# Sigmoids of the recurrence and merge gates from tanh, one root for two items, casts on GpSimd, the scan over its own factor

**Profiler page.** One profiled execution on the slowest core, in us unless ns is written; L12 is line 12 of the kernel. 1 busy time (PEld: TensorE's weight loads), 2 busy tenths in 40 slices (PEclk: granted clock), 3 DMA queues, 4 the chain that ended last, 5 costly groups with the idle time before them and its releaser, 6 DMA issues.

```text
span 3249.3 us, 46773 instructions; the slowest of 8 cores (3213.6 to 3249.3 us)
## 1 busy us (share of the span) xinstructions
PE 2718.3 (84%) x14696; PEld 1305.0 (40%) x14696; DVE 1720.8 (53%) x3091; ACT 1701.3 (52%) x3289; POOL 317.3 (10%) x843
## 2 busy tenths in 40 slices
PE   5677977799967898789986679978998779978997
PEld 2334434344422344345542335443443324433553
DVE  5764336555177535465246763365534773455633
ACT  5676545633257755542235886555433785555222
POOL 1111000011101110000101110000111111000010
PEclk8788989999988999899997889989999889999999
DMA  5224633168942473125872123322899227411554
GB/s 137 39 40 99 129 75 59 27 114 163 183 131 47 78 131 61 30 47 107 155 163 75 27 58 70 61 40 44 142 168 211 53 52 124 78 31 22 91 101 108
DMA packets 80945, 290.05 MB, mean 89 GB/s; under 512 B 9664, under 2 KB 17984, under 8 KB 78016
## 3 DMA queue, kind: packets, MB, share of 16 engines
q0 software_dynamic: 62640, 227.60, 41.3%
q1 hardware_dynamic: 18064, 59.45, 5.5%
HBM read 485.44 MB, written 29.15 MB: 158 GB/s over the span
## 4 chain that ended last, share of the span: by engine, by line
PE 63%; ACT 13%; DVE 12%; issue 6%; DMA 5%; DVEq 0%; ACTq 0%; POOL 0%; SPq 0%; POOLq 0%
PE ps L793 41%; PE ps L892 10%; PE ps L879 6%; DMA sb_wring<-w 3%; PE ps L805 2%; DVE sb_m L1440 2%; DVE sb_T L1374 2%; ACT sb_m L1139 1%; ACT sb_m L1137 1%; DMA sb_sK<-ck 1%; PE ps L941 1%; DVE sb_xB L1453 1%; DMA sb_xB<-xp 1%; ACT sb_m L1141 1%; DVE sb_m L1431 1%
## 5 line engine op out<-in xcount | busy, mean ns | idle before, releaser
L793 PE MATMUL ps<-sb_xnA,sb_wring 128*128 128x512 bf16 x3200 | 779.6, 404 | 102.0 <-DMA sb_wring<-w 85.6
L793 PE MATMUL ps<-sb_xnB,sb_wring 128*128 128x512 bf16 x3200 | 731.9, 387 | 0.1
L793 PEld LDWEIGHTS ps<-sb_xnA,sb_wring 128*128 128x128 bf16 x3200 | 323.1, 103 | 520.6 <-issue 203.6
L793 PEld LDWEIGHTS ps<-sb_xnB,sb_wring 128*128 128x128 bf16 x3200 | 316.4, 100 | 385.3 <-issue 31.3
L1553 POOL DMA_DIRECT2D sb_wring<-w x368 | 194.8, 534 | 1932.8 <-PE ps L793 962.3
L1440 DVE SCALAR_TENSOR_TENSOR sb_m<-sb_m,sb_vec,sb_T 128x512 f32<-128x512 f32 x192 | 143.0, 745 | 363.7 <-ACT sb_T L1203 363.7
L1170 ACT COPY sb_m<-ps 128x512 f32<-128x512 f32 x192 | 112.6, 586 | 378.0 <-PE ps L892 229.9
L1056 ACT ACTIVATE sb_T<-sb_T 128x512 f32<-128x512 f32 (+1 forms) x220 | 124.3, 565 | 342.9 <-DVE sb_T L1501 342.5
L805 PE MATMUL ps<-sb_sq,sb_ones 128*128 128x512 bf16 x384 | 140.6, 402 | 154.9 <-ACT sb_sq L1181 102.8
L1374 DVE SCALAR_TENSOR_TENSOR sb_T<-sb_T,sb_vec 128x512 f32<-128x512 f32 (+1 forms) x240 | 162.1, 675 | 111.8 <-ACT sb_T L1112 55.2
L1504 DVE TENSOR_TENSOR sb_T<-ps,sb_T 128x512 f32<-128x512 f32 x176 | 121.5, 690 | 143.5 <-PE ps L793 136.2
(11 more groups left out here) (172 smaller groups left out, 3880.8 us busy)
## 6 DMA issues: line engine op xcount, KB each, us to landing
sb_wring<-w POOLq DMA_DIRECT2D x368, 512.0 KB, 8.0
sb_sK<-ck POOLq DMA_DIRECT2D x32, 512.0 KB, 11.5
sb_sV<-cv POOLq DMA_DIRECT2D x32, 512.0 KB, 9.5
sb_xA<-xp SPq DMA_DIRECT2D x2, 2048.0 KB, 10.3
sb_xB<-xp SPq DMA_DIRECT2D x2, 2048.0 KB, 17.7
sb_m<-xp SPq DMA_DIRECT2D x2, 2048.0 KB, 12.8
xscr<-sb_xA SPq DMA_DIRECT2D x8, 512.0 KB, 9.8
xscr<-sb_xB SPq DMA_DIRECT2D x8, 512.0 KB, 2.7
```

The source lines that it names most:

```text
L793: mm = pe.eng.matmul(bk[:, 0:T], w[:, k, half * 128:(half + 1) * 128], src[:, k, 0:T], start=(k == 0), stop=(k == NCH - 1))
```

**Old kernel.**

| what | value |
|---|---|
| median of 3 runs | 3258.1 us (3254.12 to 3273.27) |
| profiled execution | 3251.0 us, span of the slowest core 3249.3 us |
| TensorE matmul busy | 2718.3 us, 84% |
| VectorE busy | 1720.8 us, 53% |
| ScalarE busy | 1701.3 us, 52% |
| GpSimd busy | 317.3 us, 10% |
| the four mixing stages | 55 to 292, 905 to 1090, 1700 to 1945, 2500 to 2680 us |
| granted TensorE clock there | 0.84, 0.86, 0.83, 0.87 of full speed |
| TensorE's wait for weights, whole span | 85.6 us before the projections of the first tile |

**Reference program.**

```python
def rg_lru(u, h0, w_a, b_a, w_x, b_x, lam):
    ub = u.reshape(bsz, t, N_BLK, BLK)
    r = jax.nn.sigmoid(jnp.einsum('btnk,nkj->btnj', ub, w_a).reshape(bsz, t, c) + b_a)
    i = jax.nn.sigmoid(jnp.einsum('btnk,nkj->btnj', ub, w_x).reshape(bsz, t, c) + b_x)
    log_a = -LRU_C * r * jax.nn.softplus(-lam)
    a = jnp.exp(log_a)
    b = jnp.sqrt(-jnp.expm1(2.0 * log_a)) * (i * u)
    b = b.at[:, 0].add(a[:, 0] * h0)
    ...                                    # h[t] = a[t] * h[t-1] + b[t]

def layer(...):
    xn = rms_norm(x, g[0])
    hb, hc, hh, u, gc, gr = jnp.split(xn @ w_in, cuts, axis=-1)       # six parts of 1024
    ya, new_a = causal_dwconv(hc * hh, buf_a, conv_a_w)               # width 3
    y_conv = (hb * ya) @ w_conv_out
    uc, new_b = causal_dwconv(u, buf_b, conv_b_w)                     # width 4
    hseq, h_last = rg_lru(uc + conv_b_b, h0, ...)
    y_rnn = hseq @ w_rnn_out
    z = jax.nn.sigmoid(gc) * y_conv + jax.nn.sigmoid(gr) * y_rnn
    x = x + rms_norm(z @ w_mix_out, g[1])
    x = x + rms_norm(cross_attend(rms_norm(x, g[2]), mk, mv, w_q_x, w_o_x), g[3])
    gate, up = jnp.split(rms_norm(x, g[4]) @ w_ffn_in, 2, axis=-1)
    x = x + rms_norm((jax.nn.silu(gate) * up) @ w_ffn_out, g[5])
```

**Modification.** The sigmoid is computed as half of 1 + tanh(x/2): one Tanh pass in place of Exp, Ln, Exp. The factor 1 + tanh is folded into the VectorE operation that uses it, the halves into the scale and bias of the exponentials, into the root (scale -0.25, bias 0.25) and into the copy and the square behind the mixing projection. The root is one Sqrt pass over two neighbouring items (1024 columns) in place of Ln and Exp for each. The first tap of the width-3 convolution goes from VectorE to ScalarE, the bf16 cast of the convolved input from VectorE to GpSimd, the bf16 cast of the scan's result from ScalarE to GpSimd. The scan writes over its factor. GpSimd fills the halo columns an item ahead from the seventh item on, and issues weight loads right behind the first cast. The two gate matmuls have two PSUM banks of their own, the projections the other six; the scan's last part comes one item later.

```diff
@@ -174,7 +175,7 @@
         self.RS = sb("RS", [128, 24, TS], BF16)
         self.m = sb("m", [128, NCH, TP])
         self.T3 = sb("T3", [128, 3, TMPW])
-        self.T7 = sb("T7", [128, NTMP - 3, TP])
+        self.T7 = sb("T7", [128, (NTMP - 3) * TP + 4])
         self.sq = sb("sq", [128, 6, TP], BF16)
         self.sqS = sb("sqS", [128, 2, TS], BF16)
         self.ucb = sb("ucb", [128, 2, TP], BF16)
...
@@ -341,17 +342,34 @@
         s = [("pass", l, p)]
         items = [(t, c) for cp in range(4) for t in early for c in (2 * cp, 2 * cp + 1)]
         n = len(items)
-        for i in range(n + 3):
+        for i in range(n + 4):
+            if i < TWO_G:
+                s.append(("halo", items[i][0], l, items[i][1]))
+            if TWO_G <= i + 1 < n:
+                s.append(("halo", items[i + 1][0], l, items[i + 1][1]))
+            scans = []
+            if 3 <= i < n + 3:
+                scans.append(("scan", items[i - 3][0], l, items[i - 3][1]))
             if 2 <= i < n + 2:
-                s.append(("scan", *items[i - 2][:1], l, items[i - 2][1]))
+                scans.append(("iu", items[i - 2][0], l, items[i - 2][1]))
+            if i < TWO_G:
+                s += scans
             if i < n:
                 s.append(("proj", items[i][0], l, items[i][1]))
+            if i >= TWO_G:
+                s += scans
             if i == n:
                 s += [("gg", a, l, 0), ("gg", a, l, 1)]
             if 1 <= i < n + 1:
                 s.append(("gate", items[i - 1][0], l, items[i - 1][1]))
-            if i >= 3:
-                s.append(("hsb", items[i - 3][0], l, items[i - 3][1]))
+            if i < n:
+                s.append(("ya", items[i][0], l, items[i][1]))
+            if i >= 2 and i % 2 == 0 and i < n + 1:
+                s.append(("root", items[i - 2][0], l, items[i - 2][1]))
+            if i >= 4:
+                s.append(("hsb", items[i - 4][0], l, items[i - 4][1]))
+            if i < n:
+                s.append(("keep", items[i][0], l, items[i][1]))
             s += self.take_left((14, 14, 20, 24)[i] if i < 4 else 7)
         s += self.take_left(99)
         s.append(("states", l, p))
...
@@ -509,13 +531,13 @@
                 self.P.at[("item", t, l, c)] = i
                 e = (t, l, c)
                 scan = ("dve_did", "hs") + e
-                P.rotate(("u",) + e, "bank", banks, [("act_did", "uc0") + e])
-                P.rotate(("hc",) + e, "bank", banks, [("act_did", "hcs") + e])
-                P.rotate(("hh",) + e, "bank", banks, [("dve_did", "G") + e])
-                P.rotate(("hb",) + e, "bank", banks, [("dve_did", "ba") + e])
+                P.rotate(("u",) + e, "bank", banks[:6], [("act_did", "uc0") + e])
+                P.rotate(("hc",) + e, "bank", banks[:6], [("act_did", "hcs") + e])
+                P.rotate(("hh",) + e, "bank", banks[:6], [("dve_did", "G") + e])
+                P.rotate(("hb",) + e, "bank", banks[:6], [("dve_did", "ba") + e])
                 P.take(("U",) + e, [T[i % 2]], [("dve_did", "uc") + e, ("pool_did", "carB") + e])
-                P.take(("G",) + e, [T[2]], [("dve_did", "ya0") + e, ("pool_did", "carA") + e])
-                P.take(("uc",) + e, [T[3 + i % 3]], [scan])
+                P.take(("G",) + e, [T[2] if i < TWO_G or i % 2 == 1 else T[9]], [("dve_did", "ya0") + e, ("pool_did", "carA") + e])
+                P.take(("uc",) + e, [T[3 + i % 3] if i < TWO_G else T[(8, 3, 4, 5)[(i - TWO_G) % 4]]], [scan])
                 P.take(("hcs",) + e, [T[6]], [("dve_did", "G") + e])
                 P.take(("ya",) + e, [T[7]], [("dve_did", "ba") + e])
                 P.take(("ba",) + e, [("R", self.name(t), c)], [("pe_did", "yc", t, l, NCH - 1)])
...
@@ -523,23 +545,21 @@
             elif k == "gate":
                 e = step[1:]
                 i = self.P.at[("item",) + e]
-                P.rotate(("ga",) + e, "bank", banks, [("act_did", "er") + e])
-                P.rotate(("gx",) + e, "bank", banks, [("act_did", "ei") + e])
-                P.take(("tr",) + e, [M[0]], [("act_did", "a2e") + e])
-                P.take(("ti",) + e, [M[1]], [("dve_did", "iu1") + e])
-                P.take(("a",) + e, [M[2 + i % 2]], [("dve_did", "hs") + e])
+                for name, bk, end in (("ga", banks[6], "r"), ("gx", banks[7], "i")):
+                    if bk in P.pinned:
+                        P.rotate((name,) + e, "bank", banks[:6], [("act_did", end) + e])
+                    else:
+                        P.take((name,) + e, [bk], [("act_did", end) + e])
+                P.take(("ti",) + e, [M[i % 2]], [("dve_did", "iu1") + e])
+                P.take(("a",) + e, [M[(2, 3, 6, 7)[i % 4]]], [("pool_did", "hsb") + e, ("pool_did", "carH") + e])
                 P.take(("a2",) + e, [M[4 + i % 2]], [("dve_did", "iu") + e])
-            elif k == "scan":
-                e = step[1:]
-                i = self.P.at[("item",) + e]
-                P.take(("hs",) + e, [M[6 + i % 2]], [("act_did", "hsb") + e, ("pool_did", "carH") + e])
             elif k == "hsb":
                 _, t, l, c = step
                 P.take(("hsb", t, l, c), [("R", self.name(t), 8 + c)], [("pe_did", "yr", t, l, NCH - 1)])
             elif k == "gg":
                 e = step[1:]
-                P.rotate(("gc",) + e, "bank", banks, [("act_did", "egc") + e])
-                P.rotate(("gr",) + e, "bank", banks, [("act_did", "egr") + e])
+                P.rotate(("gc",) + e, "bank", banks, [("act_did", "gc") + e])
+                P.rotate(("gr",) + e, "bank", banks, [("act_did", "gr") + e])
                 s4 = ((0, 1), (2, 6), (7, 5), (3, 4))[nz % 4]
                 nz += 1
                 P.take(("tgc",) + e, [T[s4[0]]], [("dve_did", "z") + e])
...
@@ -852,7 +876,7 @@
     def pe_gate(self, t, l, c):
         pe = self.pe
         T = self.size(t)[0]
-        pe.wait_ge("dve_did", "ucb", t, l, c)
+        pe.wait_ge("pool_did", "ucb", t, l, c)
         pe.wait_ge("bd_in", l)
         ucb = self.ucb[:, self.P.at[("ucb", t, l, c)][1], 0:T]
         for g, name in enumerate(("ga", "gx")):
...
@@ -1003,15 +1027,24 @@
                 self.act_proj(*step[1:])
             elif k == "gate":
                 self.act_gate(*step[1:])
-            elif k == "hsb":
+            elif k == "ya":
+                _, t, l, c = step
+                T, nseq, L = self.size(t)
+                act.wait_ge("dve_did", "G", t, l, c)
+                self.wait_free(act, "ya", t, l, c)
+                self.act_do(a.activation(out=self.slot("ya", t, l, c)[:, 0:T].rearrange("p (s t) -> p s t", s=nseq),
+                                         in_=self.G3(t, l, c)[:, :, 2:2 + L], func=AF.Copy,
+                                         scale=self.vcol("caw", 3 * l + 2, c)), "ya2", t, l, c)
+            elif k == "root":
                 _, t, l, c = step
                 T = self.size(t)[0]
-                act.wait_ge("dve_did", "hs", t, l, c)
-                self.wait_free(act, "hsb", t, l, c)
-                self.act_do(a.copy(out=self.R(t)[:, 8 + c, 0:T], in_=self.slot("hs", t, l, c)[:, 0:T]), "hsb", t, l, c)
+                act.wait_ge("act_did", "a2e", t, l, c + 1)
+                a2 = self.m[:, 4:6, 0:T]
+                self.act_do(a.activation(out=a2, in_=a2, func=AF.Sqrt, scale=-0.25, bias=self.cst[:, 2:3]), "a2", t, l, c)
+                self.C.mark("act_did", "a2", t, l, c + 1)
             elif k == "gg":
-                self.act_sigm(("gc",) + step[1:], "tgc", 0.0)
-                self.act_sigm(("gr",) + step[1:], "tgr", 0.0)
+                self.act_tanh("gc", "gc", "tgc", 0.0, *step[1:])
+                self.act_tanh("gr", "gr", "tgr", 0.0, *step[1:])
             elif k == "out":
                 self.act_out(*step[1:])
             elif k in ("rstd", "prstd"):
...
@@ -1124,42 +1157,34 @@
         T, nseq, L = self.size(t)
         return self.slot("G", t, l, c)[:, 0:nseq * (WA + L)].rearrange("p (s w) -> p s w", s=nseq)
 
-    def act_sigm(self, key, place, bias):
+    def act_tanh(self, key, bank, place, bias, *e):
 
         act = self.act
-        a = act.eng
-        e = key[1:]
-        T = self.size(key[1])[0]
-        dst = self.slot(place, *e)[:, 0:T]
-        bk = self.bank({"r": "ga", "i": "gx"}.get(key[0], key[0]), *e)[:, 0:T]
-        act.wait_ge("pe_did", {"r": "ga", "i": "gx"}.get(key[0], key[0]), *e)
+        T = self.size(e[0])[0]
+        act.wait_ge("pe_did", bank, *e)
         self.wait_free(act, place, *e)
-        self.act_do(a.activation(out=dst, in_=bk, func=AF.Exp, scale=-1.0, bias=bias), "e" + key[0], *e)
-        act.wait_ge("act_did", "e" + key[0], *e)
-        self.act_do(a.activation(out=dst, in_=dst, func=AF.Ln, bias=self.cst[:, 1:2]), "l" + key[0], *e)
-        act.wait_ge("act_did", "l" + key[0], *e)
-        self.act_do(a.activation(out=dst, in_=dst, func=AF.Exp, scale=-1.0), *key)
+        self.act_do(act.eng.activation(out=self.slot(place, *e)[:, 0:T], in_=self.bank(bank, *e)[:, 0:T], func=AF.Tanh,
```

(186 more changed lines are left out.)

**Forecast.** VectorE was taken to set the pace at 8.7 us a wide item in the four stages. Saving 93 us on 64 wide items and some 20 us elsewhere gave 3258 - 113 = 3145 us, range 3070 to 3235.

**After the run.** Change in run time: +0.94%.

The changed kernel takes 1.0094 times as long as before (95% interval 1.0049 to 1.0139): 3286 to 3294 us, against 3254 to 3273 us. The forecast was 3145 us.

A forecast was written before the change was run, and what follows sets the result against it.

The forecast's parts named there:

- No engine is full there; they hold one another up in a ring through the PSUM banks: Four stages of projections, convolutions, recurrence gates and scan, 847 us: TensorE busy 610, VectorE 620, ScalarE 638, waiting through PSUM.
- The work removed and added: Per wide item in the four stages: VectorE loses 0.9 us, leaving about 8.1; ScalarE loses 4.1, gains 0.6 and 1.28, leaving 6.9.
- VectorE still sets the pace, 8.7 us an item: Wide items of the four stages: VectorE at 8.1 us plus gaps bounds each, saving 1.45 us on each of 64, 93 us.
- The starting value: Steady-state time of one 512-wide item before the change, in the four stages: 10.17 us.
- the 0.6 us added for gaps: Allowance for VectorE's gaps on a wide item, from 8.1 us of operations to 8.7 us.
- Two table loads for each pair of items, 1.28 us an item: ScalarE in the four stages: added work if Sqrt sits in another table set than Exp and Tanh, 1.28 us an item.
- The rival that was named (GpSimd's casts slow, or in the way of gates and weight loads): Four stages: GpSimd's casts and table loads take a wide item to 10.8 us, kernel 3300 us; chance of slower 0.06.
- the rival's other half: ScalarE's table loads in the four stages, which with GpSimd's casts might take a wide item to 10.8 us.
- The narrow items, the shorter TensorE gaps and the weight loads issued earlier add some 20 us: Four stages: a further saving of some 20 us besides the 93 us from wide items.
- Nothing comes of the merge gates: Merge stage: its gates lose four ScalarE passes, but TensorE sets that stage, so no saving.

**Why the prediction was wrong.**

**Main cause.** The changed kernel is 0.9% slower although ScalarE has 279 us and VectorE 62 us less work, because the change closed a ring of waits of 11.1 us between the two, longer than either engine's work on an item. The ring: VectorE's product with the root; ScalarE's first Tanh, which waits for it because it writes into the slot that this product reads; the second Tanh and two Exp, with a table load ahead of them for every second item; ScalarE's first tap; VectorE's other two taps, its product with hb, the next item's three convolution passes and the product of hc and hh; and the product with the root again. In the other items the load ahead of the Tanh is missing, but the Sqrt load, the root pass and two copies stand between ScalarE's tap and the next item's convolution. So a wide item of the second passes took 11.2 us each time; before, three of four took 10.2 us and the fourth, behind waits of TensorE for weights, 13.3 to 16.5 us, 11.0 us in the mean. The ring ate up the saving, and 26 of the 44 us by which the four stages grew (means of eight cores) came in at their ends, where in the fourth stage TensorE waited 9.5 us for a Tanh of the ring. Two runs show the ring. With the first Tanh written into a slot that is free anyway, and not one operation fewer, the kernel took 0.9849 of the time before (about 3205 us) and items of 10.02 and 8.74 us in turn. With that and without the Sqrt table it took 0.9716 (3153 to 3171 us) and 8.7 us for three of four wide items.

**"No engine is full there; they hold one another up in a ring through the PSUM banks": right as to the ring, not as to its link.** The same four stages carried all of the change: 47 of 49 us on core 0; in the mean of eight cores they grew by 44 us and the span by 42 us. But the link that cost the time was a slot in SBUF; PSUM banks appear only in the wait at the end of a stage.

**The work removed and added: right in size, but for small terms.** The prediction reckoned with 6.9 us of ScalarE and 8.1 us of VectorE on an item; VectorE's operations on an item took 8.2 to 8.5 us in the trace. Left out was that each of the two Exp passes, which now take their bias from memory as well as their scale, went from 706 to 812 ns (14 us in all). The Trainium skill, "ScalarE: Activation LUTs", section "What ACT_TABLE_LOAD costs", puts a per-partition pointer operand at about 93 ns; the 106 ns of this trace agree roughly. Also left out: VectorE's scan went from 1284 to 1396 ns on average and its product with the root from 692 to 769 ns, some 10 us in all; with both casts taken off GpSimd again they took 1284 and 683 ns, so it is GpSimd's work beside them that lengthens them.

**"VectorE still sets the pace, 8.7 us an item": the step that failed.** The item took 11.17 us. The step added up each engine's work and took the larger sum, as though the order of the passes and the slots that they write did not matter. The times to add were those around the chain of waits. The 2.5 us between forecast and fact would be 158 us over 64 wide items; the total was off by 145 us. The starting value was also too low: 10.17 us was the time of three wide items in four, and their mean was 11.0 us. The number 8.7 was right for an open ring: with the slot moved and the Sqrt table left out, 8.66 and 8.73 us were measured. That is in part luck, since the operations took up to 8.5 and not 8.1 us and the 0.6 us added for gaps covered the difference.

**Two table loads for each pair of items, 1.28 us an item: right as work, wrong as to place.** They were booked on ScalarE, where there was room. In the changed kernel one load stands in the ring in each item: the one back to the table of Tanh and Exp behind the wait for VectorE, the one for Sqrt ahead of the copies that the next convolution needs. With a square in place of the root (80 loads fewer, and results that are not the reference's) the kernel took 0.9862 of the time before. The Trainium skill, "ScalarE: Activation LUTs", section "Table sets: the hidden batching unit", names Exp and Tanh as one set and Sqrt as another, and says to batch calls by set. The trace agrees, with 86 loads at the Tanh and root lines. In the section "What ACT_TABLE_LOAD costs" the Trainium skill counts a drain of about 1.38 us on top of each load; here the Sqrt pass began 1.30 us after its load did, and that load 0.02 us after the pass ahead of it ended, so the measurement says 1.28 us and no more.

**The rival that was named (GpSimd's casts slow, or in the way of gates and weight loads): the time did end on that side, but not for that cause.** The casts took 0.61 us each (0.80 us into one of the two destinations), and with both put back on VectorE and ScalarE the kernel took 3323.1 us in one execution, against 3286 to 3294 us, and the median of cores 4 to 7 was 28 us slower (3303.4 against 3275.0 us). The table loads, the rival's other half, did cost time: without 80 of them the kernel took some 76 us less. They cost it as links of the ring.

**"The narrow items, the shorter TensorE gaps and the weight loads issued earlier add some 20 us": wrong.** The two intervals that end at a narrow item went from 8.9 and 7.1 us to about 10.0 and 8.5 us. The wait for weights in the four stages was 75 us before on the slowest core and 60 us after on its slowest, but over the whole span it hardly changed: 71 to 92 us by core before, 73 to 89 us after. Where it went away, in the second passes, the ring set the pace anyway; with the first Tanh moved to its own slot it was back (6.23 us).

**"Nothing comes of the merge gates": the runs agree.** All but 3 us of core 0's loss lies between the first and last gate matmuls of the mixing stages, and the rest of the span stayed as it was. The merge gates were not changed by themselves in any run.

**What stays open.** The third stage grew by 26 us on core 0 and the fourth by 1 us. In the mean of eight cores, 10 us of the third stage's growth lie in its first six intervals, 9 us in the other seventeen and 7 us behind the last product G; the fourth stage lost 7.5 us at its end too, but its first six intervals became 9 us shorter. In the first six items of a pass the scan still stands ahead of the next convolution, and ScalarE's copy waits for it; how much of the 10 us this explains, and how much the lower granted clock in the third stage (0.75 against 0.83), was not tried apart. The first tap put back on VectorE gained some 80 us (one execution, 3204.8 us) and not the 55 us expected; 25 us of it lie in the first four intervals of the second and third stages, and why these got shorter was not tried.
